# Casting all weight blocks of the first head straight into their slots, with the conversions behind the x load

### Which function is being tuned?

```python
h = rms_norm(x, norm_g)
proj = einsum('bsd,dc->bsc', h, w_in)          # 17408 columns
# q,k,v (12 heads of 128), z_attn, conv B,C,v,z, mem q,z, 3*2048 gates
a  = combine(dilated_causal_attn(rms_norm(q_g), rms_norm(k_g), v_g)  # 3 groups: (window, dilation)
             for g in ((128, 1), (512, 4), (2048, 16))) * silu(z_attn)
c  = conv_b * causal_dwconv3(conv_c * conv_v) * silu(z_conv)
mo = cross_attn(rms_norm(mem_q), rms_norm(mk), mv) * silu(z_mem)     # 256 memory tokens
merged = g0 * (a @ w_br_attn) + g1 * (c @ w_br_conv) + g2 * (mo @ w_br_mem)   # g = sigmoid(gates)
y = x + merged @ w_out
```

### What does the change do?

- All 19 blocks of the first head are cast from the f32 weights straight into slots (NDIRECT = 19); `w_cast` has one semaphore per slot. Blocks 6 to 18 are each asked for once the block that held the slot before has had its last use.
- The conversions that ran beside the last x tiles (on the arrival of tiles 11 to 15) go; conversions begin behind the cast of block 9, in steps given by a table. The scratch copies of the 19 blocks, for the second sequence, are made in the merge of the first.
- The first load of the norm gain (gb) moves from the head of ScalarE's queue to SyncE's, behind x tile 0. The identity is now first in ScalarE's queue.
- Between the sequences, x tiles 1 and 2 of the next sequence are asked for after output tiles 1 and 4, no longer at once with tile 0.

```diff
-NDIRECT = 6
+NDIRECT = 19
-        w_cast = [dsig("w_cast%d" % i) for i in range(NDIRECT)]
+        w_cast = [dsig("w_cast%d" % i) for i in range(NW)]
+        gain_first = dsig("gain_first")
...
-                pe.wait_ge(*(w_cast[n] if n < NDIRECT else w_in_slot[n % NW]).at(n))
+                pe.wait_ge(*(w_cast if n < NDIRECT else w_in_slot)[n % NW].at(n))
...
             def output(si):
                 act.wait_ge(*full(("br", si, 15, 3, 2)))
-                for i in range(3):
-                    load_x(si + 1, i)
+                load_x(si + 1, 0)
...
+                        if n in (1, 4):
+                            act.wait_ge(*y_add.at((si, n)))
+                            load_x(si + 1, 1 if n == 1 else 2)
...
-            act.dma_start(out=gb, in_=norm_g.partition_broadcast(128)).then_inc(*gain_in.tick((0, "x")))
             act.dma_start(out=ident[:], in_=c_ident).then_inc(*ident_in.tick("all"))
...
-                convert_upto(min(NDIRECT + 4 + n * 3 // 2, n + CONV_AHEAD))
+                convert_upto(min(NDIRECT + 18 + (n - NDIRECT) * 3 // 2, n + CONV_AHEAD))
...
             def startup():
...
                 for n, i in ((4, 5), (5, 9)):
                     pl.wait_ge(*xsig(0, i).at((0, i)))
                     direct(n)
-                for n, i in ((7, 11), (8, 12), (9, 13), (10, 14), (11, 15)):
-                    pl.wait_ge(*xsig(0, i).at((0, i)))
-                    convert_upto(n)
+
+            def first_head():
+                for n in range(NW, NDIRECT):
+                    pl.wait_ge(*full(w_last.get(n - NW, ("t", 0))))
+                    direct(n)
+                    if n >= 9:
+                        convert_upto(NDIRECT + {9: 2, 10: 4, 11: 9, 12: 9, 13: 9, 14: 9, 15: 11, 16: 13, 17: 15, 18: 17}[n])
...
             def merge(si):
                 for dc in range(16):
                     ahead(place[si, "in", C_G // 128 + dc])
-                    if si == 0 and dc in (2, 4, 6, 8, 10, 12):
-                        convert(*plan[dc // 2 - 1])
+                    if si == 0:
+                        convert(*plan[dc])
+                        if dc >= 32 - NDIRECT:
+                            convert(*plan[dc + NDIRECT - 16])
...
             startup()
+            first_head()
             for si in range(nseq):
                 for h in range(4):
-                    head(si, h)
+                    if si or h:
+                        head(si, h)
                     conv_and_attention(si, h)
...
                 load_x(i)
+                if i == 0:
+                    sp.dma_start(out=gb, in_=norm_g.partition_broadcast(128)).then_inc(*gain_first.tick((0, "x")))
```

More of the change, by code:

```diff
@@ L1081, in norm_scale @@
                 if i in (0, 16):
-                    dve.wait_ge(*gain_in.at((si, "x" if i == 0 else "m")))
+                    dve.wait_ge(*(gain_in if si or i else gain_first).at((si, "x" if i == 0 else "m")))
                 dve.wait_ge(*nrm_act.at(("rstd", si, i)))
@@ L1284, in ahead @@
             def ahead(n):
-                convert_upto(min(NDIRECT + 4 + n * 3 // 2, n + CONV_AHEAD))
+                convert_upto(min(NDIRECT + 18 + (n - NDIRECT) * 3 // 2, n + CONV_AHEAD))
             def direct(n):
                 name, j = plan[n]
-                pl.dma_start(out=wblock(n), in_=wsrc[name][j]).then_inc(*w_cast[n].tick(n))
+                pl.dma_start(out=wblock(n), in_=wsrc[name][j]).then_inc(*w_cast[n % NW].tick(n))
             def startup():
```

### Where does the old version spend its time?

The page is one execution under the profiler, slowest core; times in us unless marked ns, Lnnn a source line. Parts: engine busy times, 40 slices in busy tenths (PEclk is TensorE's granted clock), DMA queues, the critical chain, the costliest instruction groups (busy, mean ns, idle before and its releaser), DMA issues.

```text
span 5179.9 us, 68104 instructions; the slowest of 8 cores (5148.0 to 5179.9 us)
## 1 busy us (share of the span) xinstructions
PE 5103.0 (99%) x25688; PEld 2426.2 (47%) x25688; DVE 1407.5 (27%) x1633; ACT 1321.6 (26%) x2241; POOL 801.2 (15%) x818
## 2 busy tenths in 40 slices
PE   6899999999999999999999999999999999999999
PEld 3454445454444444444445545454544444444444
DVE  4223434432211111112322334434322111111111
ACT  5222433334521111111212333334244111111100
POOL 0002121111122222211100011110211111111111
PEclk8999999999999999999999999999999999999999
DMA  8654553423233433416841111111110111111165
GB/s 217 134 130 96 117 114 86 98 70 70 63 80 86 101 87 82 103 43 203 238 158 53 70 58 50 49 42 60 44 35 28 47 44 44 43 56 46 47 187 171
DMA packets 141550, 459.68 MB, mean 89 GB/s; under 512 B 17072, under 2 KB 54064, under 8 KB 132912
## 3 DMA queue, kind: packets, MB, share of 16 engines
q1 hardware_dynamic: 104000, 271.62, 16.2%
q0 software_dynamic: 17504, 135.29, 14.4%
q10 hardware_dynamic: 19728, 48.42, 2.8%
HBM read 498.25 MB, written 157.29 MB: 127 GB/s over the span
## 4 chain that ended last, share of the span: by engine, by line
PE 95%; DMA 4%; DVE 0%; issue 0%; ACT 0%; SPq 0%; POOL 0%; DVEq 0%; ACTq 0%; POOLq 0%
PE ps L533 95%; DMA wp<-ws_v 1%; DMA vs<-big 1%; PE ps L549 1%; DMA y<-tmp 1%; DMA big<-x 0%; DMA tmp<-x 0%; DVE big L1077 0%; DMA wp<-ws_in 0%; DMA wp<-w_v 0%; ACT big L798 0%; DVE tmp L1074 0%; SPq L1401 0%; POOL big L1360 0%; ACT hT L798 0%
## 5 line engine op out<-in xcount | busy, mean ns | idle before, releaser
L533 PE MATMUL ps<-hT,wp 128*128 128x512 bf16 x15872 | 3526.7, 379 | 2.3 <-DMA wp<-ws_in 2.3
L533 PEld LDWEIGHTS ps<-hT,wp 128*128 128x128 bf16 x15872 | 1550.8, 98 | 1847.0 <-issue 11.7
L798 ACT ACTIVATE tmp<-ps 128x512 f32<-128x512 f32 (+1 forms) x1384 | 800.9, 592 | 3075.3 <-PE ps L533 3069.8
L1074 DVE TENSOR_TENSOR tmp<-ps,tmp 128x512 f32<-128x512 f32 x704 | 485.6, 690 | 2172.4 <-PE ps L533 1871.4
L533 PE MATMUL ps<-big,wp 128*128 128x512 bf16 (+1 forms) x2816 | 602.7, 369 | 0.0
L1077 DVE SCALAR_TENSOR_TENSOR big<-ps,small,tmp 128x512 bf16<-128x512 f32 (+1 forms) x208 | 430.6, 2073 | 440.8 <-ACT tmp L798 432.9
L533 PE MATMUL ps<-wp,big 128*128 128x512 bf16 (+1 forms) x2560 | 479.0, 349 | 0.0
L533 PEld LDWEIGHTS ps<-big,wp 128*128 128x128 bf16 x2816 | 275.5, 98 | 306.7
L798 ACT ACTIVATE tmp<-tmp 128x512 f32<-128x512 f32 (+1 forms) x616 | 386.1, 627 | 58.5 <-ACT tmp L798 2.6
L1355 POOL TENSOR_TENSOR tmp<-tmp 128x512 f32<-128x512 f32 x128 | 161.6, 1262 | 1437.3 <-DVE tmp L1074 1437.3
L533 PE MATMUL ps<-wp,hT 128*128 128x512 bf16 x1536 | 346.3, 387 | 35.5 <-DMA wp<-ws_v 15.6
(11 more groups left out here) (36 smaller groups left out, 948.9 us busy)
## 6 DMA issues: line engine op xcount, KB each, us to landing
wp<-ws_in SPq DMA_DIRECT2D x246, 512.0 KB, 3.6
ws_in<-w_in POOLq DMA_DIRECT2D x124, 512.0 KB, 7.8
tmp<-x POOLq DMA_DIRECT2D x128, 256.0 KB, 5.3
y<-tmp SPq DMA_DIRECT2D x128, 256.0 KB, 4.6
big<-x SPq DMA_DIRECT2D x16, 1024.0 KB, 10.4
wp<-ws_kv SPq DMA_DIRECT2D x32, 512.0 KB, 4.1
wp<-ws_out SPq DMA_DIRECT2D x32, 512.0 KB, 4.5
big<-x ACTq DMA_DIRECT2D x16, 1024.0 KB, 9.5
```

The costliest lines, as they stand in the source:

```text
L533: return pe.matmul(out, lhsT, rhs, start=start, stop=stop, skip_group_check=True)
L798: return act.activation(out=out, in_=in_, func=func, **kw)
L1074: return dve.tensor_tensor(out=out, in0=in0, in1=in1, op=op)
```

### How fast was the old version?

| | |
|---|---|
| time, median of 3 runs | 5225.52 us |
| all runs | 5225.52, 5736.49, 5211.94 us |
| the profiled execution | 5181.52 us, span 5179.9 us |
| spans of the cores in it | 5148.0 to 5179.9 us, granted clock 0.994 to 0.997 |
| TensorE busy | 5103.0 us |
| VectorE, ScalarE, GpSimd busy | 1407.5, 1321.6, 801.2 us |
| HBM read, written | 498.25 MB, 157.29 MB |

### Faster or slower?

Change in run time: -1.1%.

| | before | after |
|---|---|---|
| times compared | 5208.0, 5211.9, 5225.5 us | 5156.6, 5156.8 us |
| ratio of the two | | 0.9888, 95% interval 0.9847 to 0.9929 |
| profiled execution | 5181.5 us | 5156.8 us |
| spans of the cores in it | 5148.0 to 5179.9 us | 5137.8 to 5155.2 us |
| TensorE busy in it | 5103.0 us | 5069.8 us |

The change makes the kernel 1.1% faster: 58 us of 5215 (the mean of the three times before), by the interval 37 to 80.

What follows compares the result with a forecast made beforehand. The prediction took TensorE as the bound, busy 5103.0 of 5179.9 us, with most waits in the first 300 us. Its terms, 12 + 14 + 7 + 3 + 1 = 37 us, taken from 5225 gave 5188 us, between 5155 and 5215 us.

Steps and rivals of the forecast that it cites:

- The conversions beside x hold up a store of value rows, and so ScalarE and TensorE; 12 us.: Startup: value-row store in flight 33.47 us, TensorE waits 13.8 us for hT; landing in 10 to 15 us gains 12 us.
- Cast straight into slots, both waits for value weights go; 14 us.: Second and third value streams: scratch loads wp<-ws_v cost 15.6 us of waits; casts nearly remove both, 14 us gained.
- The clock falls behind these waits; 7 us come back.: Around the early waits: granted clock fell to 0.78 and 0.80; about 7 us come back there and in neighbouring windows.
- The start gains 3 us; the turn 1.: Start: x ahead of the gain and identity earlier, estimated 3 us gained; turn between the sequences, 1 us.
- within 2%: Whole kernel: neither gain nor loss of 2% (104 us) in easy reach; chance 0.97 for a time within 2%.

Runs made afterwards that it cites:

- the second execution: The kernel before, unchanged, profiled a second time: this profiled execution took 5223.5 us, against 5181.5 us in its first profile.

### Why was the prediction right in its direction and short in its size?

**The main cause.** Before the change, the first head was held up by its weights' detour: each block behind the first six was read in f32, written as bf16 to HBM and read back, while x, the memory tiles and the value stores used the same DMA engines. TensorE waited for these scratch loads between the value streams and at the end of the head. In an execution of 5223.5 us the slowest core waited 32.1 us for value weights and 19.1 us for memory weights from the scratch, and 14.2 us for hT. With the casts the first two are zero, and with the conversions behind x so is the third. The work itself is not saved: the scratch copies of the 19 blocks are made later, in the merge, and HBM reads rise from 498.25 to 505.07 MB; what goes is the detour in the one stretch where TensorE had to wait for it. On the latest core load 2000 of TensorE's weight loads came at 428.6 and 464.6 us in two executions before, and at 390.9 us after: 38 and 74 us. Of that the casts are the larger part: with the conversions put back beside x and the casts kept, that load came at 401 us in the mean of four cores, against 417 and 433 us before and 389 us after. So the casts give 16 to 32 us there and the place of the conversions 12 us. Over whole spans the share of the casts is larger still: the mean core of a die took 5185 us before, 5149 us with the casts alone, and 5144 us after, 36 and 6 us.

**"The conversions beside x hold up a store of value rows, and so ScalarE and TensorE; 12 us."** Right in mechanism, and in size up to the end of the first head. The store took 33.47 us before and 9.5 us after. With five conversions put back beside x tiles 11 to 15, it took 33.88 us and TensorE waited 14.2 us for hT on one core, 16.2, 12.3 and 7.7 us on three others, and the end of the first head came 13 us later in the mean of the four. Over timed runs of that kernel, though, the mean core took only 6 us more, so in most of them this wait seems to cost less. The Trainium skill, "DMA: Bandwidth & Descriptors", section "Queues, rings and completion order", says that each DMA engine takes turns between the queues it has work for, a packet at a time; by that rule a store in ScalarE's queue shares the engines with GpSimd's conversions though nothing orders the two, and the trace agrees as far as it goes: 0.5 MB took 33.88 us in the crowd and 9.5 us out of it.

**"Cast straight into slots, both waits for value weights go; 14 us."** Right in mechanism, mis-sized. They went, on all cores. But 15.6 us was the figure of one core in one execution; in another execution the slowest core waited 32.1 us.

**What the sum left out.** The loads at the end of the first head. Cores that had escaped the earlier waits met theirs there: 9.3 to 10.8 us for ws_in on cores 1, 2, 5 and 6 in the first profile, and 19.1 us for ws_kv on the slowest core in the second. From the end of the head to load 2000 the mean core took 78.2 us before and 69.9 us after, 8.3 us that no term had.

**"The clock falls behind these waits; 7 us come back."** Right in kind, and near in size on the core it was priced from. Between 45 and 480 us the granted clock of that core was at the lower level (1.2 GHz) for 31 us, in three stretches that began inside a wait and outlasted it. TensorE worked in only 11 us of them; half of that, an estimated 6 us, is what the clock cost. On the slowest core of the second execution it was 75 us, 25 of them busy, an estimated 12 us. After the change it was 0 on all cores. The Trainium skill, "TensorE: Matmul & The Clock Gate", section "HAM oscillation — how this bites in real kernels", reckons half of the throttled time as lost; that would make 15 us of the 31, and here it is less, as TensorE stood idle in most of it. With the hT wait put back the window of 80 to 100 us shows a clock of 0.73, and the same window after the change 1.00.

**"The start gains 3 us; the turn 1."** Neither was seen, and no row priced the 3 us. With the gain and the x requests put back the kernel took 5154.2 us, against 5156.6 us. The first value unit even started 3.5 us later with the change, and the end of the first value stream did not move (111.0 against 110.9 us). The turn between the sequences took 277.6 us with the change and 276.9 us before, in the mean of the cores.

**What was given back, and was not foreseen.** Near 565 us all cores of the changed kernel waited 3 to 9 us for a scratch load. In the first profile before three cores did, for 0.7, 1.3 and 3.1 us, in the second six, for 0.3 to 3.5 us. With the conversions of the gate stream left to a later place the wait was 0.2 to 2.1 us, that stretch 6.2 us shorter, and the kernel took 5141.9 us. Pacing the conversions two blocks further ahead did nothing (5155.7 us). What is open is why the same three conversions, in the same order among the same loads, hurt less before: there the loads landed in 10.7 to 15.6 us, against 16.1 to 19.3 us. After the change all 8 cores come to that point within 4 us of each other, before they were spread over 23 us, and they might disturb one another; that was not tried.

**The step that failed.** The forecast took 37 us, priced from the slowest core of one profiled execution, and subtracted them from the 5225 us of the timed runs. But that execution took 5181.5 us. The 44 us between the two were in sight and were not asked about; a second profile puts 36 of 42 us before load 2000, where the waits that the change removes lie. Within its own execution the sum was near: 36 of the 37 us were due before load 2000, and 38 us were measured there. That is in part luck, since the 3 us of the start did not come and the waits went whole, 29 us where it had 26. What it lacked there is what was given back behind: 8 us near 565 us and 5 us at the turn on the latest core, so that 25 us were left. In the second execution the waits for value weights, memory weights and hT and the lost clock come to an estimated 78 us on the slowest core, and 74 us of them show at load 2000. The measured gain of 58 us lies between the 25 us against the mild execution and the 67 us against the second one. So 5188 us was 31 us too high, and the 5156.6 us measured lies at the very bottom of the stated 5155 to 5215 us. The chance of 0.97 for "within 2%" stood, and for the reason given: all of TensorE's idle time was under 77 us in the profile used. In the other execution the core was slower by 42 us more, and even 67 us of 5223.5 is 1.3%.

### What carries over to other kernels?

When the timed runs are longer than the profiled one by more than the effect in question, profile the kernel again before pricing anything: the waits that a change removes may be the ones that vary. On a chip whose cores crowd each other, look at the waits of all cores; the time is that of the worst one, and a change that also evens them out gains more than the mean shows (58 us here, against 41 us for the mean core). And keep bulk transfers away from a load that the next matmuls need: here three conversions started with it went with landings of 16 to 19 us in place of 11 to 13, and moving them by a place gained 8 us.

### What did the hardware show?

**Neighbouring cores fare unlike.** In the first profile of the kernel before, of each two cores 0/1, 2/3, 4/5 and 6/7 one had the hT wait (12.6 to 15.1 us on cores 0, 3, 4 and 7) and the other hardly (0 to 2.9 us). In the second profile it was other cores, but again one of each two: 1, 2, 4 and 7 at over 14 us, their neighbours 2.8 to 9.6 us. The program is the same on all of them. The Trainium skill, "HBM Reference", section "Specifications (TRN2)", has two cores share an HBM domain, about 716 GB/s for both; that would let one of a pair be served late, and the pattern of the two profiles would fit. With the conversions put back beside x both of cores 6 and 7 waited, 12.3 and 14.2 us, which fits it less well. No run here takes a pair apart, so this is argued only.

**A delay spreads.** The conversions moved without the casts cleared the store, and put 30.89 us on a memory tile and 26.77 us on its gain instead, since these were next in the crowded stretch. Here moving the conversions alone only moved the victim; with the casts in, the second trip through HBM was out of this stretch, and the same kind of move gained time.
